# RWKV-7 recurrence: pairs of 64x64 products in one layout instead of block-diagonal operands and swapped copies

**Profiler page.** The page is one execution under the profiler, slowest core; times in us unless marked ns, Lnnn a source line. Parts: engine busy times, 40 slices in busy tenths (PEclk is TensorE's granted clock), DMA queues, the critical chain, the costliest instruction groups (busy, mean ns, idle before and its releaser), DMA issues.

```text
span 1377.4 us, 29392 instructions; the slowest of 8 cores (1369.5 to 1377.4 us)
## 1 busy us (share of the span) xinstructions
PE 1218.5 (88%) x11820; PEld 989.5 (72%) x11820; DVE 739.7 (54%) x1309; ACT 693.5 (50%) x1961; POOL 386.6 (28%) x358
## 2 busy tenths in 40 slices
PE   1767999999688888888888988898999999989997
PEld 1655666687466666666666656587999998869997
DVE  2899111522766767676766666537566667432002
ACT  2654322421777777777777777815444444141001
POOL 1366110422343333333333333223222222020000
PEclk9898999999999999999999999999999999989999
DMA  6220443242111111011111131033555553545880
GB/s 202 77 77 16 141 153 134 101 136 77 63 32 33 32 33 33 32 33 33 33 32 32 33 84 73 18 107 99 182 182 184 184 182 106 180 160 198 293 298 20
DMA packets 45173, 141.69 MB, mean 103 GB/s; under 512 B 4784, under 2 KB 6960, under 8 KB 45040
## 3 DMA queue, kind: packets, MB, share of 16 engines
q1 hardware_dynamic: 39504, 119.82, 27.0%
q0 software_dynamic: 5248, 19.34, 3.6%
q10 hardware_dynamic: 288, 0.66, 0.2%
HBM read 122.49 MB, written 17.30 MB: 101 GB/s over the span
## 4 chain that ended last, share of the span: by engine, by line
PE 63%; ACT 19%; DVE 12%; issue 3%; POOL 2%; DMA 1%; DVEq 0%; ACTq 0%; POOLq 0%
PE ps L701 61%; ACT Xb L1319 8%; ACT Btk L1319 2%; ACT Ktk L1319 2%; DVE xl L1640 2%; DVE xs L1652 2%; DMA h<-xT 1%; ACT T L1399 1%; DVE h L1629 1%; ACT rhs_sb L1357 1%; POOL xl L557 1%; PE ps L796 1%; ACT SA L1360 1%; DVE wl L1605 1%; DVE Mh L1707 1%
## 5 line engine op out<-in xcount | busy, mean ns | idle before, releaser
L1725 DVE STREAM_TRANSPOSE XTb<-ps 64x256 f32<-64x256 f32 x256 | 114.4, 447 | 63.9 <-PE ps L701 59.1
L1319 ACT ACTIVATE Xb<-ps 64x128 f32<-64x128 f32 x512 | 138.3, 270 | 18.8 <-DVE XTb L1725 13.8
L701 PE MATMUL ps<-xhl,cwh 128*128 128x256 f32 x768 | 143.1, 287 | 2.3 <-POOL xhl L678 1.4
L701 PE MATMUL ps<-XTb,Mh 128*64 128x128 f32 x1280 | 107.0, 286 | 40.3 <-ACT Xb L1319 35.8
L1432 ACT ACTIVATE cwh<-ring 128x1024 fp32r<-128x1024 f32 x74 | 78.7, 1063 | 106.1 <-PE ps L701 106.1
L701 PE MATMUL ps<-xh,wh 128*128 128x512 f32 (+1 forms) x296 | 99.6, 416 | 29.8 <-DVE xl L1640 25.7
L701 PEld LDWEIGHTS ps<-xhl,cwh 128*128 128x128 f32 x768 | 121.1, 194 | 4.7 <-POOL xhl L678 2.3
L641 POOL TENSOR_SCALAR SP<-S,pend 128x64 f32<-128x64 f32 x120 | 63.5, 529 | 202.4 <-DVE S L1745 176.0
L1605 DVE TENSOR_TENSOR wl<-wst,wh 128x1024 fp32r<-128x1024 f32 x27 | 37.3, 1381 | 150.4 <-ACT wh L1211 150.4
L701 PEld LDWEIGHTS ps<-XTb,Mh 128*64 128x64 f32 x1280 | 70.8, 137 | 64.9 <-issue 55.9
L701 PE MATMUL ps<-xhl,cwl 128*128 128x256 f32 x384 | 109.3, 285 | 0.0
(11 more groups left out here) (245 smaller groups left out, 2854.7 us busy)
## 6 DMA issues: line engine op xcount, KB each, us to landing
ring<-wt SPq DMA_DIRECT2D x120, 512.0 KB, 4.5
craw<-wt SPq DMA_DIRECT2D x40, 512.0 KB, 5.2
rkv_scratch<-ost POOLq DMA_DIRECT2D x32, 512.0 KB, 2.9
wst<-wt SPq DMA_DIRECT2D x27, 512.0 KB, 3.4
T<-rkv_scratch SPq DMA_DIRECT2D x32, 256.0 KB, 3.5
kin<-rkv_scratch SPq DMA_DIRECT2D x16, 256.0 KB, 2.9
vin<-rkv_scratch SPq DMA_DIRECT2D x16, 256.0 KB, 4.6
h<-xT SPq DMA_DIRECT2D x4, 767.0 KB, 22.8
```

Of the source, the lines that this page charges most:

```text
L701: return pe.matmul(o, a, b, start=start, stop=stop, skip_group_check=True)
L1319: return act.activation(dst[HD * x_:HD * x_ + HD].rearrange("q (p y) c -> q p y c", y=2)[:, :, y_, :], src[HD * y_:HD * y_ + HD].rearrange ...
L1725: dve.transpose(XTb[g][hh, :, i, :], high[hh, :, :]).then_inc(xt_r[g], 1)
```

**Old kernel.**

| what | us |
|---|---|
| median of 3 runs | 1377.93 (1376.91 to 1416.51) |
| the profiled execution | 1379.15 |
| its span, slowest core (core 7) | 1377.4 |
| spans of the 8 cores | 1369.5 to 1377.4 |
| stage 0 to 345 (projections) | 345 |
| round 0, rounds 1 to 15 | 29, 524 |
| from 898 on | 479 |

**Task.**

```python
def step(S, inp):                       # S: (heads, 64 values, 64 keys)
    r_t, w_t, k_t, v_t, a_t, b_t = inp
    sa = jnp.einsum('bhvk,bhk->bhv', S, a_t)
    S = S * w_t[:, :, None, :] + sa[..., None] * b_t[:, :, None, :] + v_t[..., None] * k_t[:, :, None, :]
    y = jnp.einsum('bhvk,bhk->bhv', S, r_t)
    return S, y
```

**Patch.** All 64x64 matrices keep one layout: head on the partition half, chunk along the columns. `cross` and `heads2` are replaced by `four`, four pairs of 64x64 products. The update goes to bank T, columns 256 to 511, as the transposed new XT; DVE transposes it whole into X (one 128x256 instruction) and ACT copies it whole into XT, after DVE. Turns of B, K, V become `four` with the 64x64 identity as the moving operand, at s = 1, 4, 8, and ACT copies each in the same slot with one instruction. The zeroed tiles, the memsets with their semaphore, and the swaps go. `KEEP_AT` becomes empty. A is written by one DVE instruction.

```diff
-    e1 = np.tile((s == f).astype(np.float32) - ((s // 2 == f // 2) & (s < f)), (1, 2)) * same_head
+    e1 = (s == f).astype(np.float32) - ((s // 2 == f // 2) & (s < f))
...
-        Ab = keep(s_b, "Ab", [P, 3, 8, 2, C])
+        Ac = keep(s_b, "Ac", [P, 3, HALF])
-        Vb = [[keep(s_b, f"Vb{a}{g}", [P, 4, 2, C]) for g in range(2)] for a in range(2)]
-        XTb, Xb = ([keep(s_b, f"{n}{g}", [P, 4, 2, C]) for g in range(2)] for n in ("XTb", "Xb"))
+        Vtk = [[keep(s_b, f"Vtk{a}{g}", [P, 4, C]) for g in range(2)] for a in range(2)]
+        XT, X = ([keep(s_b, f"{n}{g}", [P, 4, C]) for g in range(2)] for n in ("XT", "X"))
-        X0 = [keep(s_b, f"X0{g}", [P, 4, 2, C]) for g in range(2)]
...
-        KEEP_AT, KEEP_LAST_AT = (8, 12), (1, 3, 5, 7, 9, 11)
+        KEEP_AT, KEEP_LAST_AT = (), (1, 3, 5, 7, 9, 11)
+        TURN_AT = {1: U_B, 4: U_K, 8: U_V}
 # POOL
-                if e == "zero":
...
-                    pool.tensor_tensor(X0[g][:], Mh[g][:].unsqueeze(2).to_broadcast([P, 4, 2, C]), beside(e1), ALU.mult).then_inc(x0_ready, 1)
+                    pool.tensor_tensor(XT[g][:], Mh[g][:], e1.unsqueeze(1).to_broadcast([P, 4, C]), ALU.mult).then_inc(x0_ready, 1)
 # PE
-            def heads2(o, a, bb, start):
...
-            def cross(o, a, bb):
-
-                for i in range(4):
-                    p_, x_ = i // 2, i % 2
-                    ins = mm(o[HH[x_], p_ * P:(p_ + 1) * P], a[:, i, :], bb[:, i].rearrange("p a b -> p (a b)"), i < 2)
+            def four(o, a, b):
+
+                for c in range(4):
+                    ins = heads(o[:, c * C:(c + 1) * C], a(c), b(c), c == 0)
                 return ins
...
                 def turn(i, src):
 
                     pe.wait_ge(t_free[g], turns(j, g, i))
-                    for p_ in range(2):
-                        ins = pe.transpose(T_[:, p_ * P:(p_ + 1) * P], src(slice(tok[2 * p_].start, tok[2 * p_ + 1].stop)), ident)
-                    ins.then_inc(t_full[g], 1)
+                    four(T_[:, low], src, lambda c: i_c).then_inc(t_full[g], 1)
...
+                elif s % 2 == 0:
+
+                    pe.wait_ge(xt_r[g], 5 * j + m)
+                    if m == 1:
+                        pe.wait_ge(l_ready, 2 * j + g + 1)
+                    four(A_[:, low], lambda c: Mh[g][:, c, :], lambda c: X[g][:, c, :]).then_inc(wf[g], 1)
+                elif s > 1:
+
+                    pe.wait_ge(wr[g], 5 * j + m)
+                    if m == 1:
+                        pe.wait_ge(x0_ready, 2 * j + g + 1)
+                    else:
+                        pe.wait_ge(xr[g], 5 * j + m - 1)
+                    pe.wait_ge(t_free[g], turns(j, g, U_K if s < 5 else U_V if s < 9 else U_R + (s == 11 and u3)))
+                    four(T_[:, high], lambda c: Wc[g][:, c, :], lambda c: XT[g][:, c, :]).then_inc(uf[g], 1)
+                if s in TURN_AT:
                     if m > 1:
+                        pe.wait_ge(xr[g], 5 * j + m - 1)
+                    if s == 8:
+                        pe.wait_ge(v_in[a], 16 * (j // 2 + 1))
+                    turn(TURN_AT[s], ...
...
-                    heads2(B_[:, 2 * C:3 * C], Ktk[a][g][:, c, :], Vb[a][g][:, c], True)
-                    heads2(B_[:, 0:C], Lc[a][g][:, c, :], Vb[a][g][:, c], False)
+                    heads(B_[:, 2 * C:3 * C], Ktk[a][g][:, c, :], Vtk[a][g][:, c, :], True)
+                    heads(B_[:, 0:C], Lc[a][g][:, c, :], Vtk[a][g][:, c, :], False)
 # ACT
-                    for y_ in range(2):
-                        act.wait_ge(xt_r[g], 10 * j + 2 * m + y_ + 1)
-                        for x_ in range(2):
-                            ins = swap(Xb[g][:, :, x_, :], high, x_, y_)
-                    ins.then_inc(xr[g], 1)
+                    act.wait_ge(xt_r[g], 5 * j + m + 1)
+                    act.activation(XT[g][:], high, ACT.Copy).then_inc(xr[g], 1)
...
-                    for y_ in range(2):
-                        for x_ in range(2):
-                            dst = Vb[a][g][:, :, x_, :] if u == U_V else (Btk if u == U_B else Ktk)[a][g][:]
-                            ins = swap(dst, src, x_, y_)
-                    ins.then_inc(t_free[g], 1)
-                if s == 1:
-                    act.wait_ge(x0_ready, 2 * j + g + 1)
-                    for y_ in range(2):
-                        for x_ in range(2):
-                            ins = swap(Xb[g][:, :, x_, :], X0[g][:, :, y_, :], x_, y_)
-                    ins.then_inc(xr[g], 1)
+                    act.activation({U_B: Btk, U_K: Ktk, U_V: Vtk}[u][a][g][:], low, ACT.Copy).then_inc(t_free[g], 1)
 # DVE
-                    dve.transpose(XTb[g][:].rearrange("p a b c -> p (a b c)"), X0[g][:].rearrange("p a b c -> p (a b c)")).then_inc(xt_r[g], 2)
+                    dve.transpose(X[g][:].rearrange("p a b -> p (a b)"), XT[g][:].rearrange("p a b -> p (a b)")).then_inc(xt_r[g], 1)
...
-                    for i in range(2):
-                        hh = slice(HD * i, HD * i + HD)
-                        dve.transpose(XTb[g][hh, :, i, :], high[hh, :, :]).then_inc(xt_r[g], 1)
+                    dve.transpose(X[g][:].rearrange("p a b -> p (a b)"), T_[:, 256:512]).then_inc(xt_r[g], 1)
...
-                    a_half(r, 0)
-                elif e == "ac1":
-                    a_half(r, 1).then_inc(ac_r, 1)
+                    stt(out=Ac[:, r % 3, :], in0=T7[:], scalar=-1.0, in1=T4[:], op0=ALU.mult, op1=ALU.mult).then_inc(ac_r, 1)
```

More of the change, by code:

```diff
@@ L594, in prep @@
                 hp, pc = r // 2, r % 2
-                if e == "zero":
[L596 to L606, removed]
+                if e == "prev":
                     pool.wait_ge(cum_r, r + 1)
@@ L768, in a_of @@
             def a_of(j, c8):
-                return Ab[:, j % 3, c8, 0, :], Ab[:, j % 3, c8, 1, :]
-            def heads2(o, a, bb, start):
-                for i, hh in enumerate(HH):
-                    ins = mm(o[hh, :], a, bb[:, i, :], start)
-                return ins
-            def cross(o, a, bb):
-                for i in range(4):
-                    p_, x_ = i // 2, i % 2
-                    ins = mm(o[HH[x_], p_ * P:(p_ + 1) * P], a[:, i, :], bb[:, i].rearrange("p a b -> p (a b)"), i < 2)
+                return Ac[:, j % 3, c8 * C:(c8 + 1) * C]
+            def four(o, a, b):
+                for c in range(4):
+                    ins = heads(o[:, c * C:(c + 1) * C], a(c), b(c), c == 0)
                 return ins
@@ L788, in stage @@
                 tok = [slice((g * 4 + c) * C, (g * 4 + c) * C + C) for c in range(4)]
-                low = [slice(c * C, c * C + C) for c in range(4)]
-                high = [slice(256 + c * C, 256 + c * C + C) for c in range(4)]
+                low, high = slice(0, 256), slice(256, 512)
+                m = s // 2
                 def turn(i, src):
                     pe.wait_ge(t_free[g], turns(j, g, i))
-                    for p_ in range(2):
-                        ins = pe.transpose(T_[:, p_ * P:(p_ + 1) * P], src(slice(tok[2 * p_].start, tok[2 * p_ + 1].stop)), ident)
-                    ins.then_inc(t_full[g], 1)
+                    four(T_[:, low], src, lambda c: i_c).then_inc(t_full[g], 1)
                 if s == 0:
@@ L803, in stage @@
                     if j >= 1:
[L804 to L807, removed]
+                        pe.wait_ge(xr[g], 5 * j)
+                    four(T_[:, low], lambda c: Bc[:, a, tok[c]], lambda c: Ac[:, j % 3, tok[c]]).then_inc(t_full[g], 1)
                     pe.wait_ge(kb_r, j + 1)
-                    if j >= 1:
-                        pe.wait_ge(xr[g], 6 * j)
@@ L811, in stage @@
[L811 to L821, removed]
+                    four(A_[:, low], lambda c: Kc[:, a, tok[c]], lambda c: Ac[:, j % 3, tok[c]]).then_inc(l_full, 1)
+                elif s % 2 == 0:
+                    pe.wait_ge(xt_r[g], 5 * j + m)
+                    if m == 1:
@@ new lines, in stage @@
+                    pe.wait_ge(t_free[g], turns(j, g, U_K if s < 5 else U_V if s < 9 else U_R + (s == 11 and u3)))
+                    four(T_[:, high], lambda c: Wc[g][:, c, :], lambda c: XT[g][:, c, :]).then_inc(uf[g], 1)
+                if s in TURN_AT:
+                    if m > 1:
+                        pe.wait_ge(xr[g], 5 * j + m - 1)
+                    if s == 8:
+                        pe.wait_ge(v_in[a], 16 * (j // 2 + 1))
+                    turn(TURN_AT[s], {1: lambda c: Bc[:, a, tok[c]], 4: lambda c: Kc[:, a, tok[c]], 8: lambda c: vin[:, a, tok[c]]}[s])
@@ L841, in stage @@
                         for c in range(4):
-                            ins = heads(T_[:, (low, high)[i][c]], L[:, a, tok[c]], Rc[:, j // 2 % 2, low[c]], i == 0 and c == 0)
+                            ins = heads(T_[:, (low, high)[i]][:, c * C:(c + 1) * C], L[:, a, tok[c]],
+                                        Rc[:, j // 2 % 2, c * C:(c + 1) * C], i == 0 and c == 0)
                     ins.then_inc(t_full[g], 1)
```

55 lines of the change are left out of this document (17 added, 38 removed).

**Predicted.** The prediction took ACT's swapped copies and PE, by turns, to bound the kernel. From 1379.15 us it took 116 for rounds 1 to 15, 12 for round 0 and 1 for the scan-only round: 1250, range 1203 to 1318.

**After the run.** The edit saved 9.5% of the run time.

| | us |
|---|---|
| before, median of 4 | 1397.22 (1376.91 to 1436.28) |
| after, median of 4 | 1247.20 (1244.82 to 1257.69) |
| ratio | 0.9048, 95% interval 0.9019 to 0.9076 |
| profiled execution after, its span (core 5) | 1244.82, 1243.0 |

Forecast was 1250. Some executions run in a slower state, in which the cores of one die show a lower granted clock (1416.51 and 1436.28 of the four before); the medians include them, the ratios and their intervals compare fast executions alone. The spans differ by 1377.4 - 1243.0 = 134 us. First the page of the changed kernel: busy time by engine, the shares of the chain that ended last, and the queue that brings instructions.

The account below looks back on a forecast made before the run.

Parts of the forecast that it names:

- PE's own work: PE's issue and shape changes in rounds 1 to 15: from 27.4 to 21.2 us a round.
- Groups and copies: Stage operations: eight products 0.46 us, pair 0.11, transpose 0.45; ACT 14.1 and DVE 18.4 a round; POOL's starting product 0.65.
- Shape changes: On PE between stage and scan products: 48 changes a round at 0.16 us, 7.7 a round, nearly all to go.
- What is late next: Slots of a round after the change: ACT's XT copy delays scan copies, 0.79 us a slot against 0.64 of PE work.
- Nothing else moves: Rest of the kernel: no further effect, as next weights stream in during the rounds with DMA 12% busy.
- New wait on the R masks: Odd rounds, update of s = 11, group 1, waits for two DVE masks: 0.5 us every second round, 0.25 a round.
- Reset of S: Reset of S every second round: adds 0.35 us a round.
- Round 0: First round, no scan beside it: from 29 to about 17 us, 12 less, with levels from about 5 to 2.4.
- After round 15: Scan-only round after the others: one shape change fewer in each of eight chunks, 1 us less.
- rival B: Whole recurrence: without keepers the clock falls to its lower level, rounds of 43 us, 1504 us in all; chance 0.06.
- rival C: PE's pairs don't run together on one PSUM bank, 0.21 us a pair, rounds of 40.6, 1469 us; chance 0.02.
- Rival A: Order of DVE's and ACT's work is the bound, rounds of 31 us, 1312 us in all; chance 0.18.

Follow-up runs that it names:

- e9: Changed kernel with an extra other-shape product per scan slot, ACT's copies in four quarters and DVE's transposes in halves together: 1357.12 us, ratio 0.9754 to before.
- e6: Changed kernel plus one small 128x64-weight product in each of 384 scan slots, so the array shape changes twice per slot: 1326.45 us, ratio 0.9566 to before.
- e10: Kernel before the change, without its two clock keepers of slots 8 and 12: 1401.38 us, ratio 1.0072 to before.
- e4: Changed kernel with the two clock keepers of slots 8 and 12 put back: 1265.16 us (1258.09 to 1270.39), no ratio.
- e2: Changed kernel with a round's loads issued one after the other instead of within 1.4 us: 1250.41 us, ratio 0.8962 to before.
- e3: Changed kernel loading only an eighth of the columns of `kin` and `vin` from round 2 on: times scatter from 1246.88 to 1288.07 us.
- e1: The changed kernel itself run again as the base for other runs: 1260.48 us, ratio 0.9037 to before.
- e5: Changed kernel plus one small product of the surrounding 64x64 shape in each of 384 scan slots: 1264.88 us, ratio 0.9101 to before.

**Why the prediction came out, and where it did not.**

The time, 1250 against 1247, is near, and the cause is the one named: in rounds 1 to 15, 125 us less for 116. PE's own work shrank as worked out, by 88 us of busy time for 15 x 6.2 = 93. Putting back shape changes, ACT's quarters and DVE's halves takes 100 us of the gain away (e9), of which about 9 are the extra products themselves. But several terms were off, in both directions, and that they cancel is luck.

- *Groups and copies.* As taken: eight products in 0.46 to 0.47, a pair in 0.11 to 0.12, a transpose 0.448, ACT 13.7 a round for 14.1, DVE 17.8 for 18.4. POOL's starting product took 0.730 for 0.65; it was priced at nothing.
- *Shape changes: the price is right where they stand, and not all of it reaches the time.* The step had 0.16 each, 7.7 a round. The gaps are gone from the trace, and each change that is put back takes 0.16 again (e6), but the run grows by 0.08 for each. The busy time agrees with the price: PE's fell by 88 / 15 = 5.8 a round, though groups and turns grew by 0.8 and 1.6 by the prediction's terms and only 0.9 of keepers went, which leaves 7.3 for the changes. ACT's part, which the prediction did not split from its 7.5 of waits, was 52.7 / 15 = 3.5 a round.
- *What is late next: the mis-read step.* The prediction had the XT copy stand ahead of rhs_sb or SA in ACT's queue, and lost 3.6 us a round there (24 x 0.79 for 24 x 0.64) and 3 more to long operations. In ACT's loop the scan's copy is issued ahead of the stage's (so the description of the queues ahead of the prediction is wrong for ACT, and for POOL). PE's waits for rhs_sb and SA are 0.4 us in fifteen rounds. Round 1, which has no pause, took 24.4 us (its first product at 363.39, that of round 2 at 387.75), not 27.2.
- *A cost that was not foreseen covers that.* "Nothing else moves" was wrong: the issue pauses are 15.3 us on this core, 1.0 a round, and the clock is 0.98 for 0.99 in the rounds. With them rounds are 24.4 to 29.3 us long, 26.6 on the mean. Two misses of opposite sign lie behind the near hit.
- *New wait on the R masks.* 1.2 us once, in the last round, for 0.25 x 15 = 4. *Reset of S.* 5.5 for 0.35 x 15 = 5.
- *Round 0.* 20.7 for 17. Its first level took 2.4 as worked out (346.14 to 348.58), the third 4.5 (351.72 to 356.17), with PE waiting 0.62 and 1.21 for Wc: DVE's preparation of round 1 is in the way (the operation that makes A runs until 355.2 ahead of a mask), of which only a lump was reckoned. *After round 15.* The scan-only round and what follows took 1 us more, where 1 less was forecast.
- *The clock (rival B).* It stayed. e10 and e4 show the two sides: keepers earned 10 us where PE stood waiting for ACT, and in e4, where it no longer does, no gain shows.
- *One bank (rival C).* The rule of the Trainium skill, TensorEngine Tiling (Array Packing), Restrictions and Gotchas, Gotcha 1 (tiles of different row groups can't use one PSUM bank at once), would have doubled each group. Here long series of such pairs, all into one bank, run at 0.46 to 0.47 for eight products (371.19, 371.66, 372.13), where the rule would have them at 0.9. The measurement decides.
- *Rival A* fell with the waits above.

**The issue pauses, as far as they are settled.** Shown, by when they end: PE stands until its next instructions have come (the 744 pauses above). With loads about, the packet that brings them starts late: spreading the loads (e2) or thinning them (e3) halves the pauses. Slowing PE down without touching the loads makes them fewer as well: 5.8 to 11.2 us with keepers (e4) for e1's 13.5 to 28.6, and 1.9 to 4.6 with e6's changes for 9.4 to 13.0 with e5's same number of products. The kernel before, with 6684 records in 524 us instead of 10293 in 399, had its one pause, on six of eight cores, behind the weight tiles that load near 820 us at a DMA share of 1.0. Open: pauses of up to 1.0 us, and a few longer, that have a DMA share under 0.1 in the 4 us ahead of them. They too end 1.0 to 1.8 us behind a landed packet, and in the changed kernel the packet had started 5.5 us after the one before it, for 4.7 on the median of all, but what held it up is not seen. Pauses under 1 us are about half of what is left in e2 (42 of 80 us over the eight cores).

**What to carry to other kernels.**

Where PE alternates between small products of different array shapes, look at starts in order of time, and give all of them one shape before trimming any: but price the changes from a run, since a gap that stands in the trace need not lengthen the run by all of itself (0.16 in the rows, 0.08 in the time). When an engine is made denser in instructions, look for "issue" in its waits, put the packets of its instruction queue beside them, and keep bursts of loads away from where the next packet is due. Filler work for the clock belongs to the idle time that it was written for, and has to be tried again when that goes.

**What was not expected of the hardware.**

- PE runs out of instructions: pauses of up to 4.1 us (5.8 in e1), 15 to 19 us in a recurrence of 400, once it runs at 26 matmul records and as many loads a microsecond. Each ends 1.0 to 1.8 us after an instruction packet has landed. Behind the pause of 2.46 the granted clock was 0.79 and 0.87 in the two stretches of 5 us.
- A change of array shape takes 0.16 around a product of 16 columns as between full groups, and it can be hidden: 768 of them lengthened the run by 62 us, not 123.
